# A hybrid encoder layer: early loads and two sets of banks in the setup, separate marks for the dilated values, transfer times by size in the placing list

## What was changed

Five things. (1) The first loads are reordered: the gains, the first three chunks of x and both halves of the first weights come right behind the identity, ahead of the other constants; `tokF` goes to a buffer of its own. (2) `wq(0)` scales the first weights directly into `Wp`, and the reload of `Wp` from HBM goes away; the store to HBM stays. Some constants get a semaphore group of their own (`sC3`). (3) In the setup the projection alternates between banks 4, 5 and banks 0, 1. (4) `eb` loads its bias tables into two buffers of its own instead of `htmp[0]`, which the norm uses. (5) Each of the four loads of the dilation-4 values has its own buffer mark and semaphore; their lists of written buffers still contain `*bHTf, bL, bRt, bLT`. And `dma` gives `reorder` a transfer time of 3.5 + 0.007 us per KB, in place of 4.0 us for every transfer.

```diff
     def dma(eng, o, i, r, w, dsem, indep=False):
-        return op(eng, lambda e: e.dma_start(out=o, in_=i), r, w, dsem, indep)
+        kb = int(np.prod(o.shape)) * (2 if o.dtype == BF16 else 4) / 1024
+        return op(eng, lambda e: e.dma_start(out=o, in_=i), r, w, dsem, indep, cost=3.5 + 0.007 * kb)
...
-    bV23 = [Buf("v2"), Buf("v3")]
+    bV23 = [[Buf(f"v2{i}") for i in range(4)], [Buf("v3")]]
...
     dma("sp", ident_f, c_ident[:, :], [], [bC], sC, True)
+    wf_off = ar.top
+    ar.top = setup_top
+    wf = [ar.alloc([4, 768], F32) for _ in range(2)]
+    ar.top = wf_off
+    bW1 = [Buf(), Buf()]
+    dma("sp", gat, g_attn[:, :], [], [bGat], P.dma_sem("gat"))
+    dma("sp", XT[0], x[0, 0:128, :], [], [bXT[0]], sXl_[0])
+    for h in range(2):
+        dma("sp", wf[h], w_qkv[0, :, 3072 * h:3072 * h + 3072].rearrange("p (k n) -> p k n", k=4), [], [bW1[h]], sSet[h])
+    for i in (1, 2):
+        dma("sp", XT[i], x[0, 128 * i:128 * i + 128, :], [], [bXT[i]], sXl_[i])
     dma("sp", cidx, c_idx[:, 0:2], [], [bC], sC, True)
...
         def wq(p):
+            wt, bwt = (wb, bW2) if p else (Wp, bWp)
+
             def go():
                 for h in range(2):
-                    dma("sp", wf[h], w_qkv[p, :, 3072 * h:3072 * h + 3072].rearrange("p (k n) -> p k n", k=4), XB,
-                        [bW1[h]], sSet[h])
+                    if p:
+                        dma("sp", wf[h], w_qkv[p, :, 3072 * h:3072 * h + 3072].rearrange("p (k n) -> p k n", k=4), XB,
+                            [bW1[h]], sSet[h])
                     for k in range(4):
-                        ts("dve", wb[:, 4 * h + k, :], wf[h][:, k, :], gat[:, 4 * h + k:4 * h + k + 1], None, ALU.mult,
-                           None, [bW1[h]] + CONST + XB, [bW2])
-                dma("sp", dWq[p], wb.rearrange("p k n -> p (k n)"), [bW2] + XB, [bDWq[p]], sSet[2])
+                        ts("dve", wt[:, 4 * h + k, :], wf[h][:, k, :], gat[:, 4 * h + k:4 * h + k + 1], None, ALU.mult,
+                           None, [bW1[h], bGat] + XB, [bwt])
+                dma("sp", dWq[p], wt.rearrange("p k n -> p (k n)"), [bwt] + XB, [bDWq[p]], sSet[2])
             return go
...
         def eb(h):
             def go():
-                bt = htmp[0][:, 0:896].rearrange("p (t f) -> p t f", f=128)
+                bt, bbt = btb[h % 2], bBi[h % 2]
                 nm = XTn
                 e_ = EB[h % 2]
-                dma("sp", bt, biasG[h].rearrange("p (t f) -> p t f", f=128), [], [bHt[0]], sSet[4])
-                act(bt, bt, AF.Exp, [bHt[0]], [bHt[0]])
+                dma("sp", bt, biasG[h].rearrange("p (t f) -> p t f", f=128), [], [bbt], sBi[h % 2])
+                act(bt, bt, AF.Exp, [bbt], [bbt])
...
         wq(0)()
-        dma("sp", Wp.rearrange("p k n -> p (k n)"), dWq[0], [bDWq[0]], [bWp], sWp_)
...
         def xload(c):
-            dma("sp", XT[c % 3], xs[c], [], [bXT[c % 3]], sXl_[c % 3])
+            if s or c > 2:
+                dma("sp", XT[c % 3], xs[c], [], [bXT[c % 3]], sXl_[c % 3])
...
+        def banks(c):
+            return (0, 1) if s == p == 0 and c % 2 else (4, 5)
+
         def qk_mm(c):
+            QA, QB = banks(c)
...
                     else:
                         vi = it["pat"] - 1
                         lv = v_lhsT(V23[vi], 4 * it["r"] + it["kt"] if vi == 0 else it["r"], hl)
-                        rv = bV23[vi]
+                        rv = bV23[vi][it["kt"] if vi == 0 else 0]
...
-                    dma("sp", dst, src, bDV, [bV23[0], *bHTf, bL, bRt, bLT], sV23[0])
+                    dma("sp", dst, src, bDV, [bV23[0][kt], *bHTf, bL, bRt, bLT], sV23[kt])
             else:
                 src = dV.rearrange("c p n -> (c p) n").rearrange("(p r) n -> p r n", r=16)
-                dma("sp", V23[1], src, bDV, [bV23[1], *bHTf, bL, bRt, bLT], sV23[1])
+                dma("sp", V23[1], src, bDV, [bV23[1][0], *bHTf, bL, bRt, bLT], sV23[4])
```

More of the change, by code:

```diff
@@ L542, in build_program @@
     QK1, VT1 = ar.alloc([4, S], BF16), ar.alloc([NCH, 384], BF16)
+    eb_off = ar.top
     Eb = [ar.alloc([512], BF16) for _ in range(3)]
@@ L589, in build_program @@
     CONST = [bC, bC2]
+    bGat, bC3 = Buf("gat"), Buf("consts3")
+    sC3 = P.dma_sem("const3", group=True)
     sC = P.dma_sem("const", group=True)
@@ L601, in build_program @@
     sVs = [P.dma_sem(f"vs{i}") for i in range(2)]
-    sV23 = [P.dma_sem(f"v23{i}") for i in range(2)]
+    sV23 = [P.dma_sem(f"v23{i}") for i in range(5)]
     sEBl = [P.dma_sem(f"ebl{i}") for i in range(2)]
@@ L650, in setup_steps @@
         ar.top = setup_top
-        wf = [ar.alloc([4, 768], F32) for _ in range(2)]
+        ar.alloc([2, 4, 768], F32)
         wb = ar.alloc([8, 768], BF16)
-        XB = bV23 + [b for r in bOT[1] for b in r]
+        XB = bV23[0] + bV23[1] + [b for r in bOT[1] for b in r]
         qk1 = QKT[1].rearrange("p a t -> p (a t)")
@@ L658, in setup_steps @@
         assert ar.top <= setup_end
-        bW1 = [Buf(), Buf()]
         bW2, bCs, bTb = Buf(), Buf(), Buf()
-        dma("sp", gat, g_attn[:, :], [], [bC], sC, True)
         dma("sp", got, c_gout[:, :], [], [bC], sC, True)
-        dma("sp", cs[:, 0], c_cos.rearrange("(c p) j -> p c j", p=128), [], [bC], sC, True)
-        dma("sp", cs[:, 1], c_sin.rearrange("(c p) j -> p c j", p=128), [], [bC], sC, True)
-        dma("sp", gd, c_gd[0:1, :].to_broadcast([128, 256]), [], [bC], sC, True)
+        dma("sp", cs[:, 0], c_cos.rearrange("(c p) j -> p c j", p=128), [], [bC3], sC3, True)
+        dma("sp", cs[:, 1], c_sin.rearrange("(c p) j -> p c j", p=128), [], [bC3], sC3, True)
+        dma("sp", gd, c_gd[0:1, :].to_broadcast([128, 256]), [], [bC3], sC3, True)
         def wq(p):
+            wt, bwt = (wb, bW2) if p else (Wp, bWp)
             def go():
                 for h in range(2):
-                    dma("sp", wf[h], w_qkv[p, :, 3072 * h:3072 * h + 3072].rearrange("p (k n) -> p k n", k=4), XB,
-                        [bW1[h]], sSet[h])
+                    if p:
+                        dma("sp", wf[h], w_qkv[p, :, 3072 * h:3072 * h + 3072].rearrange("p (k n) -> p k n", k=4), XB,
+                            [bW1[h]], sSet[h])
                     for k in range(4):
-                        ts("dve", wb[:, 4 * h + k, :], wf[h][:, k, :], gat[:, 4 * h + k:4 * h + k + 1], None, ALU.mult,
-                           None, [bW1[h]] + CONST + XB, [bW2])
-                dma("sp", dWq[p], wb.rearrange("p k n -> p (k n)"), [bW2] + XB, [bDWq[p]], sSet[2])
+                        ts("dve", wt[:, 4 * h + k, :], wf[h][:, k, :], gat[:, 4 * h + k:4 * h + k + 1], None, ALU.mult,
+                           None, [bW1[h], bGat] + XB, [bwt])
+                dma("sp", dWq[p], wt.rearrange("p k n -> p (k n)"), [bwt] + XB, [bDWq[p]], sSet[2])
             return go
@@ L687, in rp @@
                         stt(o, cs[:, m], sc, g.unsqueeze(1).to_broadcast([128, NCH, 32]), ALU.mult, ALU.mult,
-                            CONST, [bTb])
+                            CONST + [bC3], [bTb])
             dma("sp", dRp.rearrange("c p n -> p c n"), tb.rearrange("p c m t j -> p c (m t j)"), [bTb], [bDRp], sSet[3])
@@ L705, in go @@
             def go():
-                bt = htmp[0][:, 0:896].rearrange("p (t f) -> p t f", f=128)
+                bt, bbt = btb[h % 2], bBi[h % 2]
                 nm = XTn
                 e_ = EB[h % 2]
-                dma("sp", bt, biasG[h].rearrange("p (t f) -> p t f", f=128), [], [bHt[0]], sSet[4])
-                act(bt, bt, AF.Exp, [bHt[0]], [bHt[0]])
+                dma("sp", bt, biasG[h].rearrange("p (t f) -> p t f", f=128), [], [bbt], sBi[h % 2])
+                act(bt, bt, AF.Exp, [bbt], [bbt])
                 for t in range(NT_NA):
                     pos = 6 - t if t < 7 else t
-                    tt("dve", e_[:, pos, :], bt[:, _NA_TDELTA[t], :], nm[:, t, :], ALU.mult, [bHt[0]] + CONST,
+                    tt("dve", e_[:, pos, :], bt[:, _NA_TDELTA[t], :], nm[:, t, :], ALU.mult, [bbt, bC3] + CONST,
                        [bEB[h % 2]])
@@ L716, in eb @@
             return go
+        ar.top = eb_off
+        btb = [ar.alloc([7, 128], F32) for _ in range(2)]
+        bBi, sBi = [Buf(), Buf()], [P.dma_sem("bi0"), P.dma_sem("bi1")]
         ar.top = setup_top
         XTn = QKT[1].rearrange("p a t -> p (a t)")[:, 0:2 * NT_NA * 128].bitcast(F32).rearrange("p (t f) -> p t f", f=128)
-        dma("sp", XTn, c_na.rearrange("p (t f) -> p t f", f=128), [], [bC], sC, True)
+        dma("sp", XTn, c_na.rearrange("p (t f) -> p t f", f=128), [], [bC3], sC3, True)
         zI = QKT[1].rearrange("p a t -> p (a t)")[:, 4096:6144].bitcast(I32)
@@ L1613, in final_phase @@
                 store(c)
[L1615 to L1618, removed]
+    tokF = rb[0][:, 0:NCK]
+    dma("sp", tokF, c_idx[:, 2:2 + NCK], [], [bRb[0]], P.dma_sem("tokf"))
+    cp("dve", tokw[:, 0, :, 0], tokF, [bRb[0]], [bC2])
+    ts("dve", tokw[:, 1, :, 0], tokF, float(NTOK), None, ALU.add, None, [bRb[0]], [bC2])
     setup, late = setup_steps()
```

## The computation

```python
h = rms_norm(x, g_attn)
q, k, v = split_heads(h @ w_qkv)                     # 16 heads of 64
# heads 0-7: neighbourhood attention, window 8 x 16 on a 32 x 64 grid, learned bias
out_a = neighbourhood_attention(norm(q) * scale, norm(k), v, rpb_na)
# heads 8-15: rotary, three (window, dilation) patterns joined by their denominators
for window, dilation in ((128, 1), (512, 4), (2048, 16)):
    o_i, lse_i = dilated_window_attention(rope(norm(q)) * scale, rope(norm(k)), v, window, dilation)
out_b = sum(softmax(lse)_i * o_i)
x = x + concat(rms_norm(out_a), rms_norm(out_b)) @ w_o
# 4 groups x 8 experts: best group, best two experts inside it, gated MLP of width 512
x = x + hierarchical_moe(rms_norm(x, g_ffn))
return x + sigmoid(rms_norm(x) @ w_ple_gate) * (p @ w_ple_proj)
```

## The kernel as it stood

| | |
|---|---|
| time before, median of 3 runs | 4751.87 us (4714.64 to 4758.06) |
| profiled execution's own time | 4726.81 us |
| its span, slowest core | 4725.8 us (cores: 4672.3 to 4725.8) |
| PE / DVE / ACT / POOL busy | 81% / 57% / 52% / 14% |
| mean granted clock of the cores | 0.897 to 0.905 |
| chain that ended last, by engine | PE 59%, DMA 20%, issue 8%, DVE 6%, ACT 4% |
| of the chain, DMA arena<-dV | 6% |
| transfers | 864.27 MB, mean 183 GB/s |

### Its profile

One profiled execution on the slowest core, in us unless ns is written; L12 is line 12 of the kernel. 1 busy time (PEld: TensorE's weight loads), 2 busy tenths in 40 slices (PEclk: granted clock), 3 DMA queues, 4 the chain that ended last, 5 costly groups with the idle time before them and its releaser, 6 DMA issues.

```text
span 4725.8 us, 97122 instructions; the slowest of 8 cores (4672.3 to 4725.8 us)
## 1 busy us (share of the span) xinstructions
PE 3839.4 (81%) x24708; PEld 1973.0 (42%) x24708; DVE 2692.9 (57%) x6987; ACT 2434.5 (52%) x4891; POOL 668.1 (14%) x864
## 2 busy tenths in 40 slices
PE   2578879977879977889978889549999999976778
PEld 1234546433446433446433455214444444433333
DVE  3468656777656777666777665533333333336666
ACT  2467558765458755457755455212333333325666
POOL 0000000011100011100011100222222222221111
PEclk8788889998889989888988887779999999988989
DMA  7576785677686677675668663627665666349996
GB/s 219 181 200 127 194 207 146 140 154 165 166 206 141 143 147 177 154 205 133 148 144 168 166 167 93 174 87 239 207 225 200 241 223 237 121 155 311 296 290 218
DMA packets 312607, 864.27 MB, mean 183 GB/s; under 512 B 42081, under 2 KB 102241, under 8 KB 306194
## 3 DMA queue, kind: packets, MB, share of 16 engines
q1 hardware_dynamic: 226194, 609.60, 41.4%
q0 software_dynamic: 85888, 248.46, 25.1%
HBM read 1132.88 MB, written 346.46 MB: 313 GB/s over the span
## 4 chain that ended last, share of the span: by engine, by line
PE 59%; DMA 20%; issue 8%; DVE 6%; ACT 4%; SPq 2%; another core or an unknown queue 0%; DVEq 0%; ACTq 0%; POOL 0%; POOLq 0%
PE ps L447 37%; PE ps L1429 17%; DMA arena<-dV 6%; PE ps L450 5%; DVE arena L464 5%; DMA arena<-dXM 4%; DMA arena<-dHT 3%; ACT arena L454 3%; DMA wx<-dW 2%; DMA dXM<-arena 1%; SPq L490 1%; ACT arena L479 1%; DMA arena<-w_qkv 1%; DMA dWq<-arena 1%; DVE arena L474 0%
## 5 line engine op out<-in xcount | busy, mean ns | idle before, releaser
L447 PE MATMUL ps<-arena 128*128 128x512 bf16 (+13 forms) x16192 | 2628.6, 312 | 584.2 <-DVE arena L464 237.0
L447 PEld LDWEIGHTS ps<-arena 128*128 128x128 bf16 (+1 forms) x16192 | 1283.8, 108 | 1822.2 <-issue 1386.4
L464 DVE TENSOR_TENSOR arena<-arena 128x128 bf16<-128x128 bf16 (+14 forms) x4719 | 1403.1, 331 | 763.7 <-PE ps L447 252.3
L454 ACT ACTIVATE arena<-ps 128x512 bf16<-128x512 f32 (+5 forms) x1952 | 1106.8, 580 | 1149.6 <-PE ps L447 479.1
L454 ACT ACTIVATE arena<-arena 128x8 f32<-128x8 f32 (+6 forms) x1416 | 635.3, 464 | 295.7 <-DVE arena L474 54.9
L474 DVE SCALAR_TENSOR_TENSOR arena<-ps,arena 128x512 f32<-128x512 f32 (+1 forms) x416 | 310.9, 749 | 668.2 <-PE ps L450 411.8
L1429 PE MATMUL ps<-wx,hgt 128*128 x2560 | 634.4, 381 | 67.9 <-ACT att L479 27.0
L450 PE MATMUL ps<-arena 128*128 128x128 bf16 (+1 forms) x4676 | 420.0, 234 | 228.5 <-DVE arena L469 83.7
L464 DVE TENSOR_TENSOR arena<-ps,arena 128x512 f32<-128x512 f32 (+3 forms) x674 | 446.7, 667 | 164.2 <-ACT arena L454 124.7
L450 PEld LDWEIGHTS ps<-arena 128*128 128x128 bf16 (+1 forms) x4676 | 341.6, 108 | 358.4 <-issue 292.9
L479 ACT COPY arena<-ps 128x512 bf16<-128x512 bf16 (+3 forms) x528 | 341.2, 661 | 235.9 <-PE ps L450 100.6
(11 more groups left out here) (31 smaller groups left out, 693.1 us busy)
## 6 DMA issues: line engine op xcount, KB each, us to landing
wx<-dW SPq DMA_DIRECT2D x984, 512.0 KB, 5.3
arena<-x SPq DMA_DIRECT2D x128, 512.0 KB
dXM<-arena SPq DMA_DIRECT2D x128, 512.0 KB
arena<-dXM SPq DMA_DIRECT2D x128, 512.0 KB, 7.7
arena<-dY SPq DMA_DIRECT2D x128, 512.0 KB, 7.4
arena<-dHT SPq DMA_DIRECT2D x192, 256.0 KB
dW<-w_eg POOLq DMA_DIRECT2D x64, 512.0 KB
dW<-w_eu POOLq DMA_DIRECT2D x64, 512.0 KB
```

Of the source, the lines that this page charges most:

```text
L447: op("pe", lambda e: e.matmul(o, lhsT=lhsT, rhs=rhs, start=st, stop=sp), r, w, cost=c)
L454: op("act", lambda e: e.activation(out=o, in_=i, func=func, **kw), r, w, cost=c)
L464: op(eng, lambda e: e.tensor_tensor(out=o, in0=a, in1=b, op=opx), r, w, cost=c)
```

## On the chip

The kernel now needs 3.6% less time.

| | before | after |
|---|---|---|
| median | 4754.97 us (4 runs, 4714.64 to 4815.75) | 4570.53 us (4 runs, 4531.37 to 4591.74) |
| ratio, 95% interval | | 0.964 (0.9567 to 0.9713) |
| profiled execution's span, core 5 | 4725.8 us | 4590.7 us |
| mean of the eight cores' spans | 4699.0 us | 4539.1 us |

The change made the kernel faster by 3.6%, about 171 us by the ratio. The longest of the four runs before was in the chip's slower state, and the ratio leaves it out. The profiled execution after is the slowest of its four; the two traces show 135 us on core 5 and 160 us in the mean of the cores. The time lies under the range of 4625 to 4728.

A forecast was written before the change was run, and what follows sets the result against it. Before the attention no engine was taken to bind; a chain of queued loads set the pace, with transfers nearly a floor. Setup saves 60 us and placing by transfer size 15: 4752 - 75 = 4677 us, range 4625 to 4728.

The forecast's parts named there:

- The term for the setup: Stretch before the attention: first loads sent earlier and faster chunks cut it from about 198 to 138 us, 60 us saved.
- a start at 28 us: Setup: with x and weights sent first, the first product can start near 25 to 30 us; 28 entered the sum.
- 16 chunks of 6.5 us: Setup: two sets of banks and separate bias buffers bring each chunk from 8.6 to an estimated 6.5 us.
- The 8.6 us a chunk: Setup of the kernel before: time per chunk, taken as (198 - 60) / 16, with one set of banks and shared buffers.
- The floor of 130 us: Setup: moving 37 MB at 283 GB/s takes 130 us, called nearly a floor.
- The term for the transfer times: Attention stage: of TensorE's 74.5 us of waits for dilated values, placing by size saves about 15 us.
- The reading of the marks: Loads of dilated values: they still mark the same shared buffers, so stay one behind the other; no saving counted.

## Looking back

### Why the prediction was wrong

**What was said, and what came.** 4677 us was predicted, by 60 us saved in the setup and 15 us behind it; 4570.5 us was measured, a ratio of 0.964. The direction was right. The step that failed is the size of what lies behind the setup.

**The main cause.** About two thirds of the gain lie behind the setup, where the same work is placed in another order: on the profiled core the attention stage went from 2941 to 2841 us with TensorE's busy time all but unchanged (2392 and 2379 us), and the last phase from 504.8 to 474.7. The new order comes from the transfer times in the placing list and from the separate marks of the four loads. In the last phase it is the transfer times alone, since the marks leave every engine's order there as it was: 25 us in the mean of the cores, 16 to 32 on each. It is so too for the first 24 us of the attention stage, up to the first dilated slot. For the rest of the stage the two were not measured apart. That the transfer times have the larger share there is argued, not shown: alone they move 417 of SyncE's positions, the marks alone 66. Nor is it shown that the new times help because they are nearer the truth: another order with any other times could be as good.

**The term for the setup was nearly right: 49 us, not 60.** It was a start at 28 us, then 16 chunks of 6.5 us and 6 us of drain, 110 us together. The chunks and the drain took 112.7 us. (The 8.6 us a chunk that it gave the kernel before assumed a first projection at 60 us; the chain has it at 68.1, so they were 8.1.) The start was at 36.3, and that is the step that missed. It isn't the first weights that came late: they had landed at 13.3 and 18.4 us. VectorE began to scale them only at 27.4, since five small instructions on constants stand ahead in its order and wait until 26.0 for the last constant of their group. Worked out from these times, as an estimate, this costs 12 us: the scaling ended at 33.1, and four scalings of 0.73 us behind 18.4 would have ended at 21.3. Behind the start the transfers matter, but not to the end: the three windows of 50 us move 237, 297 and 171 GB/s, 35 MB together, and the chain goes through loads of 10.7 and 11.3 us and a store of 6.8. The floor of 130 us from 37 MB at 283 GB/s was not reached. The setup rebuilt was not timed alone, and the transfer times change the order in the setup as well, so the 49 us are of both.

**The term for the transfer times was sized by one wait, and too small.** The prediction looked at TensorE's 74.5 us of waits for the dilated values and gave 15 us of it back, "since work put there is missing later". The wait fell to 8.1 us, the stage became 100 us shorter and the last phase 30 us: 130 us for a term of 15, of which the separate marks, put at nothing, may have a part. Two mistakes are in that step. First, it took filler work to be scarce. TensorE was idle for 2941 - 2392 = 549 us of this stage, and is for 462 now: its idle time was not a fixed amount to be moved about. Its waits for the dilated values fell by 66 us and its whole idle time by 87, so the rest of it shrank too: the waits for dHT (the normed and transposed x, kept in HBM) fell from 85.7 to 46.0, and all those for VectorE's additions and products (line L464) from 142.5 to 121.9, while those for its scalings (L469) rose from 5.1 to 46.9. In the first dilated slot 20.7 us of products now run while the five loads are under way, where before TensorE stood 9.6 us for the last of them.

Second, it looked at one kind of transfer, where the placing time was changed for all. If a transfer's time is set too short in the list, its reader is placed too early, and on an engine that issues in order the transfers behind it are held up too. SyncE stood for the landing of stores of dXM (x with the attention's output added, kept in HBM), before it reloaded the buffer with x or read dXM back, and everything behind it stood too. The waits of SyncE in the attention stage, before and then after (us in total, times, longest us):

```profile
SPq L267 <- DMA dXM<-arena: 447.0, 93, 17.3
...
SPq L267 <- DMA arena<-dV: 113.0, 34, 6.7
```

```profile
SPq L267 <- DMA dXM<-arena: 279.0, 64, 14.6
...
SPq L267 <- DMA arena<-dV: 84.3, 21, 10.6
```

That is 168 us less for the stores of dXM and 29 less for the chain of dV. But SyncE wasn't freed by as much: it waits more for other engines instead, and over all rows of this view its waits are 2319 us before and 2257 after, 79% of the stage in both. So the waits changed their place and SyncE still stands; that the shorter ones are what cut TensorE's waits for dHT is possible and was not tested. The gain is won over the whole stage and not at one place: counted from the barrier, the first load of dV of each dilated slot comes 24, 31, 37, 48, 60, 78, 91 and 104 us earlier.

In the last phase it is VectorE's order that changed most. VectorE waited 120.8 us for loads of dXM and now waits 96.7, and TensorE's products waited 114.6 us for VectorE and now wait 88.0, which is most of the 30 us on this core. The prediction had no term for this phase.

For large transfers the change's figures stand nearer the profile than the old flat 4.0 us. For 512 KB they give 7.1 us, where the profile before has medians of 7.7 (loads of dXM) and 7.4 (dY); for 1536 KB 14.3 us, where it has 11.0 (scaled weights), 8.5 (dilated values) and 18.6 (the first weights). Not for all: eight stores of 288 KB (the bias tables) have a median of 2.8 us and get 5.5.

The Trainium skill, "DMA: Bandwidth & Descriptors", section "Rules for kernel authors", advises to issue a load early and wait on its semaphore late. The trace agrees in so far as the five loads took no less time than before (33.3 us from the first issue to the last, 24.9 before) and TensorE's wait for them went where their first reader stands later. The same page, section "Anatomy of one DMA — SWDGE (gpsimd) path", splits the time of a transfer issued by GpSimd into about 2.0 us and a part by its bytes at 436 GB/s, which would be an estimate of 2.9 us for the 384 KB of one quarter of dV. These loads are issued by SyncE and took 4.8 to 8.1 us before, beside other traffic, and the measurement decides.

**The reading of the marks was half right.** It was said that the four loads stay one behind the other, as each still writes the same shared marks, and that held: they are issued 5 to 12 us apart in the first dilated slot after. It was overlooked that a mark of its own also lets a load start before the readers of the others are done. The placing list uses that: in the second dilated slot of each sequence the first of the five loads stands five positions further ahead among SyncE's issues. What it is worth was not measured.

**What has nothing to do with the change.** The experts took 44 us more on the profiled core and 9 us more in the mean of eight, from 26 less to 44 more. Their instructions are the same in number and in what TensorE needs (1018 and 1025 us), and their order is the same in both programs. Which of the cores happens to end last thus moves the slowest core's time by some tens of us; the sum 49 + 100 + 30 - 44 = 135 us on core 5 is under the 171 us of the ratio for that reason, and because this execution was the slowest of four.

### What to carry to other kernels

Where a list scheduler places the instructions, a new time for transfers moves all of them, not only those where the profile names one wait: size such a correction by the engine's whole idle time in the stage and by how often the issuing queue stands, not by a single row. Cut both traces at the barriers before explaining anything: two subtractions showed here that most of the gain lay outside the part that was rebuilt most. An order of instructions that is the same in two variants rules out causes without any run, while one that differs only names suspects. And a load that comes early gives nothing while the engine that uses it stands for something else first: look at what stands ahead of its reader in that engine's order.

### What the runs showed of the hardware

A load of dilated values of four times the bytes takes less than twice as long when other transfers run beside it: in the first dilated slot before, the four of 384 KB took 4.8, 8.1, 6.0 and 5.7 us from issue to landing and the one of 1536 KB 8.7; in the kernel after the medians are 5.3 and 9.3. In the last phase the loads of dXM took longer in the faster kernel (median 9.7 us, 7.7 before, at 295 GB/s against 277), and VectorE still waited less for them (96.7 us, 120.8 before).
